# Half of the B and C convolutions on VectorE, decay rows paired in TensorE's array, and other places in ScalarE's queue in an SSD layer

## The diff under test

Of the pairs 0 to 9, four (3, 5, 7 and 9) are convolved on VectorE, each in the `bc` stage or the first `ssd` stage, the other six on GpSimd as before; all sigmoids stay on ScalarE and all products on GpSimd. The sigmoids of the pairs from 2 on come one column group later in ScalarE's queue. In the `ssd` stages and in the output projection after group 3, ScalarE's pieces of the group norm and the sigmoids stand singly between units rather than two together between pairs of units, and VectorE's group norm moves behind the first low part of its pair. The decay rows are copied once to partitions 0 to 63 as well, and the rows of a pair of heads are then taken from the lower and from the upper 64 partitions in turn; the head outputs of a pair of heads, which go to different halves of the output partitions, are issued in turn too.

```diff
--- before.py
+++ after.py
@@ -421,6 +421,7 @@
         wif = staged[:, 1, 0, :]
         up = slice(DH, P)
         decays = cos[up, :]
+        decay_halves = [cos[0:DH, :], cos[up, :]]
         col_dt, col_a, col_l = sin[:, 0:P], sin[:, P:2 * P], swap[:, 0:DH]
         x_tok = squares.rearrange("p (c f) -> p c f", c=2)
         z_gate = staged[:, :, :, :].rearrange("p a b c -> p (a b c)")[:, 4 * S:6 * S]
@@ -527,6 +528,14 @@
 
             at = 2 * (n % 2) + (24 if n < 10 else 8 * (((n - 10) // 2) % 4))
             return turned[:, at:at + 2, :], turned[:, at + 4:at + 6, :]
+
+        CONV_V = (3, 5, 7, 9)
+
+        def conv_done(n):
+
+            if n in CONV_V:
+                return sem("cv_v"), 2 * CONV_V.index(n) + 2
+            return sem("cv"), n + 1 - sum(v < n for v in CONV_V)
 
         def z_tiles(m):
 
@@ -684,7 +693,7 @@
 
                 src, ft = conv_tiles(n)
                 room, sig = conv_room(n)
-                pool.wait_ge(sem("cv"), n + 1)
+                pool.wait_ge(*conv_done(n))
                 pool.wait_ge(sem("cv_sig"), n + 1)
                 pool.tensor_tensor(src, room, sig, ALU.mult).then_inc(sem("cv_out"), 1)
             def rope_tables(l):
@@ -783,7 +792,11 @@
                                  sem("m_conv"))
                 if s.get("pre") == "x":
                     for n in range(10):
-                        conv_pair(n)
+                        if n not in CONV_V:
+                            conv_pair(n)
+                        if n == 4:
+                            pool.wait_ge(sem("d_rows"), 1)
+                            pool.dma_start(cos[0:DH, :], cos[up, :]).then_inc(sem("d_both"), 16)
                         if n:
                             gate_pair(n - 1)
                     gate_pair(9)
@@ -815,7 +828,7 @@
             def conv_sigmoid(n):
 
                 room, sig = conv_room(n)
-                act.wait_ge(sem("cv"), n + 1)
+                act.wait_ge(*conv_done(n))
                 wait(act, sem("cv_out"), n - 1)
                 act.activation(sig, room, ACT.Sigmoid).then_inc(sem("cv_sig"), 1)
 
@@ -1124,17 +1137,21 @@
                         if s.get("turned") and isinstance(p, int) and p == 0 and c == 0:
                             turned_high(6, s["turned"], T["x_low"] - 6)
                             turned_high(7, s["turned"], T["x_low"] - 6)
-                        if s["next"] is not None or not (isinstance(p, int) and 2 * p + c == s["ng"] - 1):
+                        g = 2 * p + c if isinstance(p, int) else None
+                        if s.get("ssd_end") and g == 0:
+                            high_unit(2 * s["G0"] + 2)
+                            y_squares(s["ssd_end"])
+                            high_unit(2 * s["G0"] + 3)
+                            z_sigmoid(2 * s["ssd_end"] + 1)
+                            y_deviation(s["ssd_end"])
+                        elif s.get("ssd_end") and g == 1:
+                            high_unit(2 * s["G0"] + 4)
+                            y_high(s["ssd_end"])
+                            high_unit(2 * s["G0"] + 5)
+                        elif s["next"] is not None or not (isinstance(p, int) and 2 * p + c == s["ng"] - 1):
                             high_parts(s["G0"] + c + 1, p)
-                        g = 2 * p + c if isinstance(p, int) else None
                         if s.get("pre") in E_AT:
                             e_pieces(E_AT[s["pre"]] + g)
-                        if s.get("ssd_end") and g == 0:
-                            z_sigmoid(2 * s["ssd_end"] + 1)
-                            y_squares(s["ssd_end"])
-                        if s.get("ssd_end") and g == 1:
-                            y_deviation(s["ssd_end"])
-                            y_high(s["ssd_end"])
                         if s.get("pre") == "x" and g == 0:
                             act.wait_ge(sem("d_x"), 1)
                             own.then(act.activation(stdf[up, S:2 * S], stdf[up, 0:S], ACT.Abs))
@@ -1151,8 +1168,8 @@
                             act.activation(ncol_a[:, :], ps[:, 7, P:S], ACT.Copy, scale=-1.0)
                             act.activation(swap[:, 0:DH], ps[:, 7, S:S + DH], ACT.Copy)
                             act.activation(skip[:, :], ps[:, 7, 384:416], ACT.Copy).then_inc(sem("d_cols"), 1)
-                        if s.get("pre") == "bc" and g >= 2:
-                            conv_sigmoid(g)
+                        if s.get("pre") == "bc" and g >= 3:
+                            conv_sigmoid(g - 1)
                         if s["evac"] in ("gate_y", "silu"):
                             act.wait_ge(sem("evacuated"), s["G0"] + c + 2 * p + 1)
                             act.activation(sq[:, 0].rearrange("p a b -> p (a b)"), big[:, 1, :], ACT.Sigmoid
@@ -1282,22 +1299,30 @@
                 if k == "ssd":
                     g = s["g"]
                     ended = g % 4 != 0
-                    high_parts(s["G0"] + 1, 0)
+                    u = 2 * s["G0"]
+                    high_unit(u + 2)
+                    if g == 0:
+                        conv_sigmoid(7)
+                    high_unit(u + 3)
                     if ended:
                         z_sigmoid(2 * g - 1)
                         y_squares(g - 1)
+                    high_unit(u + 4)
+                    if ended:
+                        y_deviation(g - 1)
+                    high_unit(u + 5)
+                    if ended:
+                        y_high(g - 1)
                     if g == 0:
                         conv_sigmoid(8)
-                    high_parts(s["G0"] + 2, 0)
+                    high_unit(u + 6)
+                    high_unit(u + 7)
+                    act.wait_ge(sem("d_cols"), 1)
+                    decay_exps(g, 0)
                     if g == 0:
                         conv_sigmoid(9)
-                    if ended:
-                        y_deviation(g - 1)
-                        y_high(g - 1)
-                    high_parts(s["G0"] + 3, 0)
-                    act.wait_ge(sem("d_cols"), 1)
-                    decay_exps(g, 0)
-                    high_parts(s["G0"] + 4, 0)
+                    high_unit(u + 8)
+                    high_unit(u + 9)
                     decay_exps(g, 4)
                     conv_sigmoid(10 + 2 * g)
                     conv_sigmoid(11 + 2 * g)
@@ -1389,7 +1414,7 @@
 
                 for pair in range(first // 2, first // 2 + 2):
                     h, w = 8 * g + 2 * pair, weights_of(pair)
-                    dve.wait_ge(sem("s_a"), 8 * g + 2 * pair + 2)
+                    dve.wait_ge(sem("s_a"), 8 * g + first + 4)
                     if first:
                         dve.wait_ge(sem("s_y"), 8 * g + 2 * pair - 2)
                     edge = col_a.rearrange("p (c h) -> p c h", c=2)[:, :, h:h + 2].rearrange("p c e -> p e c")
@@ -1465,6 +1490,28 @@
                             own.sign(ins)
                         else:
                             ins.then_inc(sem("l_conv"), 1)
+
+            def conv_pair(n):
+
+                src, ft = conv_tiles(n)
+                room, _ = conv_room(n)
+                dve.wait_ge(sem("evacuated"), pre_G0["bc"] + n - 1)
+                wait(dve, sem("cv_out"), n - 1)
+                weight, bias = vectors["o_conv_w_2", 0][0], vectors["o_conv_b_2", 0][0]
+                for a in range(2):
+                    at = weight + 3 * 48 + ft + a
+                    own.sign(dve.tensor_scalar(room[:, a, :], src[:, a, :], columns[:, at:at + 1],
+                                               columns[:, bias + ft + a:bias + ft + a + 1], ALU.mult, ALU.add))
+                for d in range(1, 4):
+                    own.wait()
+                    for a in range(2):
+                        at = weight + (3 - d) * 48 + ft + a
+                        ins = dve.scalar_tensor_tensor(room[:, a, d:S], src[:, a, 0:S - d], columns[:, at:at + 1],
+                                                       room[:, a, d:S], ALU.mult, ALU.add)
+                        if d < 3:
+                            own.sign(ins)
+                        else:
+                            ins.then_inc(sem("cv_v"), 1)
 
             def lru_inputs(q):
 
@@ -1878,6 +1925,8 @@
                                 dve.tensor_tensor(y, y, t1, ALU.mult).then_inc(sem("yl_ready"), 1)
                         if s.get("pre") in E_AT:
                             e_pieces(E_AT[s["pre"]] + 2 * p + c)
+                        if s.get("pre") == "bc" and 2 * p + c + 1 in CONV_V:
+                            conv_pair(2 * p + c + 1)
                     def decay_inputs():
 
                         own.then(dve.tensor_copy(staged[0:32, 1, 0, 0:P].rearrange("p (a b) -> p a b", a=2),
@@ -2069,9 +2118,12 @@
                     low_parts(s["G0"] + 1, 0)
                     evacuate(g, 0)
                     base_parts(g)
+                    low_unit(2 * s["G0"] + 4)
+                    if g == 0:
+                        conv_pair(9)
```

(37 more changed lines are left out.)

## The computation

```python
def rmsnorm_2(x, w):
    xf = x.astype(jnp.float32)
    y = xf * lax.rsqrt(jnp.mean(xf * xf, axis=-1, keepdims=True) + EPS)
    return (y * w.astype(jnp.float32)).astype(x.dtype)

def causal_conv(x, w, b):
    s = x.shape[1]
    xp = jnp.pad(x, ((0, 0), (CONV_K - 1, 0), (0, 0)))
    y = b + w[0] * xp[:, 0:s]
    for tap in range(1, CONV_K):
        y = y + w[tap] * xp[:, tap:tap + s]
    return y
...
def ssd_scan(xh, dt, a, bm, cm):
    bn, s = xh.shape[:2]
    nc = s // SSD_CHUNK
    ch = lambda t: t.reshape(bn, nc, SSD_CHUNK, *t.shape[2:])
    xdt = ch(xh * dt[..., None])
    da_cs = jnp.cumsum(ch(dt * a), axis=2)
    bm, cm = ch(bm), ch(cm)
    causal = jnp.tril(jnp.ones((SSD_CHUNK, SSD_CHUNK), dtype=bool))
    da_t = jnp.moveaxis(da_cs, 2, -1)
    decay = jnp.exp(jnp.where(causal, da_t[..., :, None] - da_t[..., None, :], -jnp.inf))
    cb = jnp.einsum('bclgn,bcsgn->bcgls', cm, bm)
    y_diag = jnp.einsum('bcgls,bcgels,bcsgep->bclgep', cb, decay, xdt)
    decay_states = jnp.exp(da_cs[:, :, -1:] - da_cs)
    states = jnp.einsum('bclgn,bclge,bclgep->bcgepn', bm, decay_states, xdt)
    chunk_decay = jnp.exp(da_cs[:, :, -1])

    def step(st, inp):
        new_st, dc = inp
        return dc[..., None, None] * st + new_st, st

    init = jnp.zeros((bn, SSD_GROUPS, SSD_HPG, SSD_HEADDIM, SSD_STATE), jnp.float32)
    _, s_in = lax.scan(step, init, (jnp.moveaxis(states, 1, 0), jnp.moveaxis(chunk_decay, 1, 0)))
    s_in = jnp.moveaxis(s_in, 0, 1)
    y_off = jnp.einsum('bclgn,bcgepn,bclge->bclgep', cm, s_in, jnp.exp(da_cs))
    return (y_diag + y_off).reshape(bn, s, SSD_GROUPS, SSD_HPG, SSD_HEADDIM)

def ssd_layer(x, w_in, conv_w, conv_b, dt_bias, a_log, d_skip, gnorm, w_out):
    bn, s, _ = x.shape
    u = x @ w_in
    z, xbc, dt = jnp.split(u, [D_INNER, D_INNER + SSD_CONV_DIM], axis=-1)
    xbc = jax.nn.silu(causal_conv(xbc, conv_w, conv_b))
    xs, bm, cm = jnp.split(xbc, [D_INNER, D_INNER + SSD_GROUPS * SSD_STATE], axis=-1)
    dt = jax.nn.softplus(dt.astype(jnp.float32) + dt_bias.astype(jnp.float32))
    a = -jnp.exp(a_log.astype(jnp.float32)).reshape(SSD_GROUPS, SSD_HPG)
    xh = xs.astype(jnp.float32).reshape(bn, s, SSD_GROUPS, SSD_HPG, SSD_HEADDIM)
    y = ssd_scan(xh, dt.reshape(bn, s, SSD_GROUPS, SSD_HPG), a,
                 bm.astype(jnp.float32).reshape(bn, s, SSD_GROUPS, SSD_STATE),
                 cm.astype(jnp.float32).reshape(bn, s, SSD_GROUPS, SSD_STATE))
    y = y + d_skip.astype(jnp.float32).reshape(SSD_GROUPS, SSD_HPG, 1) * xh
    y = y.reshape(bn, s, D_INNER).astype(x.dtype) * jax.nn.silu(z)
    y = rmsnorm_2(y.reshape(bn, s, SSD_GROUPS, D_INNER // SSD_GROUPS),
                gnorm.reshape(SSD_GROUPS, D_INNER // SSD_GROUPS)).reshape(bn, s, D_INNER)
    return y @ w_out
```

## Where the time went without the edit

| | before |
|---|---|
| median of 3 runs | 3622.95 us |
| profiled execution, time | 3627.22 us |
| profiled execution, span | 3625.4 us |
| TensorE matmuls (PE) busy | 3531.9 us, 97% |
| TensorE weight loads (PEld) busy | 2935.5 us, 81% |
| VectorE (DVE) busy | 2220.3 us, 61% |
| ScalarE (ACT) busy | 1594.6 us, 44% |
| GpSimd (POOL) busy | 697.6 us, 19% |
| DMA, mean over the span | 171 GB/s |

### Its profile

The page is one execution under the profiler, slowest core; times in us unless marked ns, Lnnn a source line. Parts: engine busy times, 40 slices in busy tenths (PEclk is TensorE's granted clock), DMA queues, the critical chain, the costliest instruction groups (busy, mean ns, idle before and its releaser), DMA issues.

```text
span 3625.4 us, 45000 instructions
## 1 busy us (share of the span) xinstructions
PE 3531.9 (97%) x18462; PEld 2935.5 (81%) x18462; DVE 2220.3 (61%) x2152; ACT 1594.6 (44%) x1762; POOL 697.6 (19%) x527
## 2 busy tenths in 40 slices
PE   7999999999999999999999999999999998999998
PEld 6777888888878777888888878888888887877886
DVE  5566646464646566655555558767576645664675
ACT  4555333333344554333333346444544433553553
POOL 1231000000001320000000010950000389640640
PEclk9999999999999999999999999999999999999999
DMA  5344455555555344555555545555444443344443
GB/s 204 142 157 157 179 189 192 187 185 187 186 184 181 135 161 163 186 187 189 191 187 186 197 157 181 186 186 186 147 144 167 158 174 128 140 149 165 151 155 135
DMA packets 89855, 618.38 MB, mean 171 GB/s; under 512 B 10240, under 2 KB 12544, under 8 KB 16464
## 3 DMA queue, kind: packets, MB, share of 16 engines
q1 hardware_dynamic: 83952, 601.99, 45.8%
q0 software_dynamic: 3136, 11.35, 1.0%
q10 hardware_dynamic: 2592, 2.55, 0.2%
HBM read 613.75 MB, written 2.10 MB: 170 GB/s over the span
## 4 chain that ended last, share of the span: by engine, by line
PE 86%; DVE 5%; POOL 4%; ACT 2%; DMA 2%; issue 2%; DVEq 0%; SPq 0%; POOLq 0%; ACTq 0%
PE ps L2251 25%; PE ps L2253 13%; PE ps L2209 7%; PE ps L2210 7%; PE ps L2211 7%; POOL wide L675 2%; PE ps L2307 2%; PE ps L2664 2%; PE ps L2665 2%; PE ps L2666 2%; PE ps L2283 1%; PE ps L2284 1%; PE ps L2285 1%; DVE wlo L1357 1%; PE ps L2346 1%
## 5 line engine op out<-in xcount | busy, mean ns | idle before, releaser
L2251 PE MATMUL ps<-act,whi 128*128 128x512 f32 x4384 | 1559.8, 398 | 18.6 <-DVE wlo L1350 18.6
L1350 DVE TENSOR_TENSOR wlo<-raw,whi 128x2048 fp32r<-128x2048 f32 x418 | 974.6, 2352 | 497.3 <-ACT whi L921 496.9
L2253 PE MATMUL ps<-act,wlo 128*128 128x256 f32 x4384 | 1237.4, 282 | 0.0
L921 ACT ACTIVATE whi<-raw 128x2048 fp32r<-128x2048 f32 x418 | 797.5, 1912 | 745.1 <-DMA raw<-in_w_down 309.1
L2251 PEld LDWEIGHTS ps<-act,whi 128*128 128x128 f32 x4384 | 828.3, 189 | 222.3 <-issue 25.9
L2253 PEld LDWEIGHTS ps<-act,wlo 128*128 128x128 f32 x4384 | 827.1, 189 | 0.5
L2209 PE MATMUL ps<-whi,act 128*128 128x512 f32 x1152 | 456.4, 396 | 9.1 <-DVE act L1434 9.1
L1357 DVE TENSOR_TENSOR wlo<-raw,whi 128x2048 fp32r<-128x2048 f32 x152 | 357.7, 2357 | 160.1 <-ACT whi L813 160.1
L2210 PE MATMUL ps<-wlo,act 128*128 128x512 f32 x1152 | 455.6, 396 | 0.0
L2211 PE MATMUL ps<-whi,act 128*128 128x512 f32 x1152 | 455.6, 395 | 0.0
L813 ACT ACTIVATE whi<-raw 128x2048 fp32r<-128x2048 f32 x152 | 289.7, 1913 | 154.3 <-DMA raw<-in_w_in 48.6
(11 more groups left out here) (392 smaller groups left out, 4616.0 us busy)
## 6 DMA issues: line engine op xcount, KB each, us to landing
raw<-in_w_up SPq DMA_DIRECT2D x128, 1024.0 KB, 4.8
raw<-in_w_down SPq DMA_DIRECT2D x128, 1024.0 KB, 4.8
raw<-in_o_w_in SPq DMA_DIRECT2D x80, 1024.0 KB, 4.8
raw<-in_e_w_in SPq DMA_DIRECT2D x64, 1024.0 KB, 4.8
raw<-in_w_in SPq DMA_DIRECT2D x60, 1024.0 KB, 4.8
raw<-in_w_o SPq DMA_DIRECT2D x32, 1024.0 KB, 4.8
raw<-in_e_w_out SPq DMA_DIRECT2D x32, 1024.0 KB, 4.8
raw<-in_o_w_out SPq DMA_DIRECT2D x32, 1024.0 KB, 4.8
```

The costliest lines, as they stand in the source:

```text
L921: act.activation(whi[:, slot, :], raw[:, slot, :], ACT.Copy).then_inc(sem("hi_ready"), 1)
L1350: dve.tensor_tensor(wlo[:, slot, :], raw[:, slot, :], whi[:, slot, :].bitcast(F32), ALU.subtract).then_inc(sem("lo_ready"), 1)
L2251: pe.matmul(ps[:, b + f, :], whi[:, slot, w], a[:, kt, :, :].rearrange("p a t -> p (a t)"), start=(kt == 0), stop=False)
L2253: ins = pe.matmul(ps[:, b + f, S:2 * S], wlo[:, slot, w], a[:, kt, 0, :], start=False, stop=(kt == KT - 1))
```

## Timing with the edit

The kernel now needs 1.2% less time.

With the change the kernel takes 3582.72 us (median of four runs, 3581.25 to 3584.82) against 3624.11 us before: 41.4 us, or 1.2%, faster (ratio 0.9883, 95% interval 0.987 to 0.9895). The forecast was 3574 us, 3558 to 3600 us.

A forecast was written before the change was run, and what follows sets the result against it. TensorE was taken to bound the kernel through idle time, clock lost after idling and its own work. Terms 27 + 8 + 14 - 3 gave 46 us off; the likeliest case, pairing at work, 49 us off: 3574 us, range 3558 to 3600 us.

The forecast's parts named there:

- Which waits go: TensorE's waits in the SSD layer (low parts, group norm's low half, head weights): 27 us of 32.9 us idle time go.
- The reason given: ScalarE's order holds up high parts; six convolutions on GpSimd end that chain, single pieces between units most short waits.
- No new wait: VectorE, waiting for GpSimd's products ahead of pairs 5 and 7, may delay low parts by 2 to 3 us in all.
- The clock: TensorE's clock lost around the stalls, 6.9 us, with smaller dips about 8 us, comes back with the idle time.
- The pairing: Decay rows, 32 us: matmuls on both 64-row halves run together, half goes, 16 us; three chances in four, so 12 us.
- The head outputs: Head outputs of a pair of heads, issued in turn on TensorE: 2 us gained.
- The slower outcome that was feared: VectorE starves TensorE of low parts 10 us and more at each of four pairs, pairing gives nothing: about 3635 us; slower 0.03.

## Looking back

### Why the prediction was right, and where its terms were not

The main cause of the measured 41 us is that TensorE, which bounds this kernel, waits less for pieces that ScalarE and VectorE owe it, works faster behind the waits that are gone, and has less to do. The profiled span fell by 45.9 us. Of this, 17.5 us are waits in the SSD layer (34.5 to 17.0 us), 1.2 us idle time ahead of that layer, which the change does not touch, and 27.2 us busy time. Of the busy time the decay rows' overlap is 13.7 us (31.8 us on one half of the rows, 18.1 us on two) and the head outputs about 0.8 us, which leaves some 12.7 us for the same matmuls at a better clock. Undone one at a time in the changed kernel, the places of the group norm cost 21.5 us (3604.2 us), the convolutions on VectorE 12.9 us (3595.6 us) and the pairing of decay rows 7.4 us (3590.1 us), so the group norm's places are the largest single part. That the three sum to 41.8 us is partly chance, since they share waits: the pairing alone on the kernel before was worth 5.6 us.

- **Which waits go: right.** The forecast was that about 27 of 32.9 us of waits in the SSD layer would go. The low parts' wait fell from 18.1 to 4.5 us, and those of 9.1 us for the group norm's low half and 5.7 us for head weights went altogether: 28.4 us.
- **The reason given: right on ScalarE's order, not on what cures it.** ScalarE's order was blamed. With the group norm's pieces put back, the 9.1 us wait returned as 9.1 us, with 9.0 us of short waits for low parts. But six convolutions rather than ten on GpSimd were to end the waits for low parts ahead of the first group, and that is not what ended them: with all ten on GpSimd and the sigmoids at their new places, ScalarE still waited 62.4 us for GpSimd (68.5 us before) and TensorE waited for low parts only 2.1 us in all. The convolutions on VectorE prevent a wait that the forecast did not name: without them the first products of B and C waited 10.7 us for their tiles.
- **No new wait: the step that failed.** The forecast counted 2 to 3 us for VectorE's waits for GpSimd's products (they were 7.9 us on VectorE, and low parts cost TensorE 2.0 us there), and nothing for a new stall. There was one of 11.0 us at the head of the second group, so total waits fell by 17.5 us, not 27. The change puts the sigmoid of pair 9 behind the first decay exponentials; GpSimd stood 17.6 us waiting for it with pairs 10 and 11 behind it, and ScalarE later stood waiting for those. With this sigmoid moved ahead of one unit and the exponentials the kernel took 3569.5 us, 13.2 us less. The diff showed the place, and a walk along GpSimd's queue past the last pair spoken of would have found it.
- **The clock: right in kind, too small.** TensorE ran at half clock behind waits, and 8 us were expected back. By the account above some 12.7 us came back. The granted clock in steps of 5 us, weighted by TensorE's busy time, gives an estimate of 10 us: from 2880 us on 12.8 us were lost before and 2.5 us after, 2 us of these behind the new stall. The Trainium skill, "TensorE: Matmul & The Clock Gate", section "What's actually happening", says that the throttled clock is the default and that activity lifts it, with levels of 1.2 and 2.4 GHz; this trace agrees as far as it goes, with 0.50 granted in the 4 us behind the new stall.
- **The pairing: mechanism right, gain in time too large.** Two halves of the array's rows do work at the same time: with the same order, banks and instructions to wait for but both rows on one half, the rows took 31.8 us, and 18.1 us on two. The Trainium skill, "TensorEngine Tiling (Array Packing)", section "Theoretical Speedup", gives up to twice where the small dimension is at most 64; here, with 64 rows, it was 31.8 / 18.1 = 1.76 times. But 14 us were taken for it with the head outputs, as if all matmul time saved were time gained, and it was worth 7.4 us. The rest came back as waits: 11.4 us of them without the pairing, 17.0 us with it. I first put that down to the new stall, which begins at a time that GpSimd sets; that was wrong, for with the stall gone the pairing was worth 7.5 us, with waits of 2.5 us without and 6.8 us with it, and on the kernel before the waits rose from 34.5 to 40.1 us. It is lost with and without the stall: short waits for ScalarE's and VectorE's pieces grow when TensorE gets faster. What exactly limits them then, the engines' queues or the weights' arrival, no run here separates.
- **The head outputs: 2 us were taken, about 0.8 us came.** At full clock a set of 16 records took 1.58 us before and 1.53 us after, 0.05 us less in each of 16 sets.

The sum had a slip of 1 us: with the pairing fully at work its terms, 27, 8, 16, 2 and -3, give 50 us, where 49 was written. That 46 to 49 us expected and 41.4 us measured lie near each other is partly luck. Against a sum of 46 us, the waits of the profiled pair fell by 9.5 us less than taken, because of the new stall; against that stood 4.7 us more of clock, 0.5 us more of matmul time, a cost of 3 us that is already within the measured waits, and 1.2 us that are no part of the change, which makes 45.9 us. The medians are 4.6 us closer together than that pair. The matmul time did fall as forecast, but about half of what the pairing saved was paid back in waits, which is why it is worth only 7.4 us when undone alone. The slower outcome that was feared, VectorE starving TensorE of low parts at each of four pairs, did not come: those waits were 2.0 us in all. How much the sigmoids' later places in the `bc` stage bring by themselves, and the head outputs' new order, was not tried.

### What to carry to other kernels

When work is moved to another engine, follow the old engine's queue past the moved part: what it does next starts when the last handshake of the moved part is answered, and a sigmoid placed some 11 us late cost 13 us one stage later. Let pieces of a side computation stand singly between the units that feed TensorE, and put whatever another engine is waiting for ahead of long pieces nobody waits for. When two things are changed against one wait, undo each alone: here the later sigmoids ended the wait for low parts, and the convolutions on VectorE kept another, for the tiles themselves, from coming up behind it. Do not count matmul time saved in a nearly full stage as time gained until a run shows it, since the engines that feed TensorE have to follow; here 13.7 us saved gave 7.4 us.

### What the runs showed of the hardware that was not expected

- Eight records of a matmul with 64 rows and 256 columns in f32 took 1.99 us on one half of the rows and 1.13 us on two in turn, each record as long as before (about 400 ns): the gain can be seen in the union of the records only, not in the mean duration of one. The start of the next instruction says the same: it came 1.92 us after the first of the eight before, and 1.07 us after it in the changed kernel.
- The head outputs of two heads, on different halves of the output partitions, took 35.7 us before and 32.4 us after by the sum over their four groups, though only their order was changed. Little of this is a gain by the order: the four groups lie over each other, so their sum counts time twice. At full clock it is 2.15 us a set before and 2.03 us after, while a set of 16 records takes 1.58 us from end to end before and 1.53 us after, 0.8 us over 16 sets. The rest is clock: before, one set ran at half clock behind the 5.7 us wait. The halves probably overlapped before the change already. This is an estimate: the sums of squares, 64 records of 256 columns on the whole array, took 15.2 us before, 0.24 us each, and at that rate eight records of 256 columns and eight of 128 would take 2.9 us rather than 1.58 us.
